# The end of an expert round: the gather of the next tokens moved between the last transpose and the last narrow step

### What is the reference?

```python
def moe_swiglu(h, router, we_gate, we_up, we_down):   # h: 1 x 256 x 1024
    logits = (h @ router).astype(jnp.float32)
    top_v, top_i = lax.top_k(logits, TOP_K)           # TOP_K = 2, N_EXPERTS = 8
    top_w = jax.nn.softmax(top_v, axis=-1)
    gates = jnp.sum(jax.nn.one_hot(top_i, N_EXPERTS, dtype=jnp.float32) * top_w[..., None], axis=-2)
    gates = gates.astype(h.dtype)
    out = jnp.zeros_like(h)
    for e in range(N_EXPERTS):
        out = out + gates[..., e:e + 1] * swiglu(h, we_gate[e], we_up[e], we_down[e])
    return out

def swiglu(h, w_gate, w_up, w_down):                  # 1024 -> 3584 -> 1024
    return (jax.nn.silu(h @ w_gate) * (h @ w_up)) @ w_down
```

### Which lines change?

TensorE's order at a round's end was gather, narrow(5), transpose of group 6, last narrow step. It becomes narrow(5), transpose of group 6, gather, last narrow step. ScalarE and VectorE take the last weight half, the last activations and the first two weight halves of the next round ahead of the gathered tokens, and the third half of the next round after them. No instruction is added or removed.

```diff
@@ TensorE
                     elif g < GROUPS - 1:
                         narrow(g - 1)
-                gather("next")
                 narrow(GROUPS - 2)
                 turn_act(GROUPS - 1)
+                gather("next")
                 narrow_last(GROUPS - 1)
                 c.leave()
@@ ScalarE
-                high(HALVES - 1)
+                high(HALVES)
+                act_high(GROUPS - 1)
+                high_next(AHEAD - 1)
                 for q in range(2):
                     act.wait_ge(*J.full("hgnext", q))
                     do(f(flat(hg_hi[:, 4 * q:4 * q + 4, :]), ps[J.bank("hgnext", q)][:, :], ACT.Copy), c.sig("gather_high", "next", q))
-                high(HALVES)
-                high_next(AHEAD - 1)
-                act_high(GROUPS - 1)
                 high_next(AHEAD)
                 c.leave()
@@ VectorE
-                low(HALVES - 1)
+                low(HALVES)
+                act_low(GROUPS - 1)
+                low(AHEAD - 1, next_)
                 gathered("next")
-                low(HALVES)
-                low(AHEAD - 1, next_)
-                act_low(GROUPS - 1)
                 low(AHEAD, next_)
                 c.leave()
```

### What did one profiled run look like?

One profiled execution on the slowest core, in us unless ns is written; L12 is line 12 of the kernel. 1 busy time (PEld: TensorE's weight loads), 2 busy tenths in 40 slices (PEclk: granted clock), 3 DMA queues, 4 the chain that ended last, 5 costly groups with the idle time before them and its releaser, 6 DMA issues.

```text
span 2167.6 us, 30224 instructions
## 1 busy us (share of the span) xinstructions
PE 2091.3 (96%) x10504; PEld 1705.3 (79%) x10504; DVE 1566.6 (72%) x2095; ACT 1251.7 (58%) x1624; POOL 17.8 (1%) x31
## 2 busy tenths in 40 slices
PE   7999998899999999999898999999999999999998
PEld 6687657759997768998656888888888888888887
DVE  6256535686664765553358989899898989989897
ACT  2221226644444364443346878788787878878786
POOL 0000000000000000001000000000000000000000
PEclk9999999999999999999999999999999999999999
DMA  9667644236553316553316999999899999989995
GB/s 309 167 232 258 242 175 150 93 100 213 178 200 98 106 58 212 179 186 114 117 59 219 372 338 361 364 334 376 322 381 331 363 345 356 379 320 381 330 363 211
DMA packets 272062, 536.14 MB, mean 247 GB/s; under 512 B 29156, under 2 KB 80877, under 8 KB 271725
## 3 DMA queue, kind: packets, MB, share of 16 engines
q1 hardware_dynamic: 266061, 527.54, 68.4%
q10 hardware_dynamic: 5072, 4.36, 0.8%
q0 software_dynamic: 848, 3.15, 0.4%
HBM read 531.87 MB, written 3.14 MB: 247 GB/s over the span
## 4 chain that ended last, share of the span: by engine, by line
PE 90%; DVE 5%; ACT 2%; DMA 1%; issue 1%; ACTq 0%; DVEq 0%; SPq 0%
PE sum L1523 12%; PE bank L719 9%; PE bank L1505 9%; PE bank L1507 9%; PE bank L1506 9%; PE sum L1164 6%; PE sum L781 6%; PE bank L1181 3%; PE bank L1183 3%; PE bank L1182 3%; PE bank L1457 1%; PE bank L735 1%; PE sum L1271 1%; PE bank L1491 1%; DMA relrow<-arena 1%
## 5 line engine op out<-in xcount | busy, mean ns | idle before, releaser
L2916 DVE TENSOR_TENSOR x_lo<-ring,x_hi 128x1024 fp32r<-128x1024 f32 x672 | 784.6, 1221 | 72.1 <-ACT x_hi L2065 47.2
L2065 ACT ACTIVATE x_hi<-ring 128x1024 fp32r<-128x1024 f32 x648 | 672.7, 1060 | 150.3 <-PE bank L1507 86.1
L1505 PE MATMUL bank<-x_hi,hg_hi 128*128 128x512 f32 x896 | 354.4, 396 | 1.2 <-DVE xtr L2874 1.2
L1507 PE MATMUL bank<-x_hi,hg_lo 128*128 128x512 f32 x896 | 349.5, 390 | 0.0
L1506 PE MATMUL bank<-x_lo,hg_hi 128*128 128x512 f32 x896 | 348.9, 389 | 0.0
L2273 DVE TENSOR_TENSOR w_lo<-ring,w_hi 128x1024 fp32r<-128x1024 f32 x130 | 158.0, 1225 | 114.7 <-ACT w_hi L1875 112.9
L719 PE MATMUL bank<-hT,ring 128*128 128x256 f32 x1024 | 231.2, 387 | 2.3 <-DVE hT L2160 2.3
L719 PEld LDWEIGHTS bank<-hT,ring 128*128 128x128 f32 x1024 | 198.5, 195 | 35.1 <-issue 7.5
L1875 ACT ACTIVATE w_hi<-ring 128x1024 fp32r<-128x1024 f32 x130 | 136.9, 1060 | 147.5 <-PE bank L1183 76.3
L1507 PEld LDWEIGHTS bank<-x_hi,hg_lo 128*128 128x128 f32 x896 | 168.1, 188 | 35.8
L1505 PEld LDWEIGHTS bank<-x_hi,hg_hi 128*128 128x128 f32 x896 | 168.4, 188 | 35.0 <-DVE xtr L2874 1.4
(11 more groups left out here) (481 smaller groups left out, 2844.5 us busy)
## 6 DMA issues: line engine op xcount, KB each, us to landing
ring<-in_sw_we_gate SPq DMA_DIRECT2D x114, 1024.0 KB, 6.8
ring<-in_sw_we_up SPq DMA_DIRECT2D x112, 1024.0 KB, 6.7
ring<-in_sw_we_down SPq DMA_DIRECT2D x112, 1024.0 KB, 6.9
ring<-in_w_in SPq DMA_DIRECT2D x36, 1024.0 KB, 7.5
ring<-in_w_ff SPq DMA_DIRECT2D x32, 1024.0 KB, 5.3
ring<-in_ada_w SPq DMA_DIRECT2D x24, 1024.0 KB, 7.2
ring<-in_w_out SPq DMA_DIRECT2D x12, 1024.0 KB, 7.3
ring<-in_cv_w_gate SPq DMA_DIRECT2D x11, 1024.0 KB, 5.1
```

Source lines behind the costliest of these rows:

```text
L1505: mm(ps[b][:, :], hg_hi[:, k, :], hi[:, cols], start=(k == 0), stop=False)
L1507: last = mm(ps[b][:, :], hg_lo[:, k, :], hi[:, cols], start=False, stop=(k == KC - 1))
L2065: go(f(x_hi[:, hp % MSLOTS, :], ring[:, s, lo:lo + PIECE // 2], ACT.Copy), c.sig("hi_ready", hp))
L2916: v.tensor_tensor(x_lo[:, hp % MSLOTS, :], ring[:, s, lo:lo + PIECE // 2], x_hi[:, hp % MSLOTS, :].bitcast(F32), ALU.subtract).then_inc(c. ...
```

### What were the times without the change?

| | before |
|---|---|
| runs, us | 2163.68, 2167.21, 2168.63 |
| median, us | 2167.21 |
| span of the profiled execution, us | 2167.6 |
| PE (TensorE matmul) busy | 2091.3 us, 96% |
| DVE (VectorE) busy | 1566.6 us, 72% |
| ACT (ScalarE) busy | 1251.7 us, 58% |
| x_lo splits of the rounds (L2916, DVE) | x672, mean 1221 ns |
| x_hi splits of the rounds (L2065, ACT) | x648, mean 1060 ns |
| HBM read | 531.87 MB, mean 247 GB/s over the span |

### What happened to the run time?

New time over old: 0.9961, so close to no change.

| | before | after |
|---|---|---|
| median, us | 2168.79 (10 runs) | 2160.99 (10 runs) |
| lowest to highest, us | 2163.68 to 2172.25 | 2155.57 to 2167.38 |
| ratio of the two | | 0.9961, 95% interval 0.995 to 0.9972 |
| span of the profiled execution, us | 2167.6 | 2156.9 |

What follows compares the result with a forecast made beforehand. The prediction took TensorE to set the pace in the expert rounds, busy 125.24 of 126.00 us. Its sum was 2167.2 - 6.1 = 2161.1 us; it forecast 2161.3 us, range 2159.0 to 2165.5.

Steps and rivals of the forecast that it cites:

- The gap closes: In front of each round's last narrow step: the gather covers ScalarE's copy, so TensorE's 0.76 us idle time goes.
- 8 x 0.76 = 6.1 us: Whole gain forecast: 0.76 us of TensorE idle time removed at each of 8 round ends, 6.1 us together.
- No new wait at the next round's start, by over 1.5 us: Next round's start: token copy, subtraction and two weight subtractions behind the gather, about 4 us, fit within about 5.6 us.
- The rival, in which tokens and weights queue up behind the late gather: Each round's start: TensorE waits 1.4 us, 0.64 us more than saved, giving 2172.3 us; chance of slower 0.04.
- The product of L2949 some 3 us early: Before the last transpose: its input product loses the gather's 3.5 us of room but is done some 3 us early.
- DMA has about 5 us of slack in a round: Expert rounds: DMA engines, at 0.96 share, should still feed a round shorter by 0.76 us.
- The milder rival: Expert rounds: DMA holds the period, gain returns as weight waits, time stays at 2167 us; chance of within 0.2% 0.20.

### Why the prediction came out right, and where its sum was short

**The main cause of the result.** The change moves the gather of the next tokens between the last transpose and the last step of narrow matmuls, the products with the down weights. At the end of each of the 8 expert rounds TensorE transposed the last activations and then stood idle for 0.76 us until ScalarE had copied them. With the change the gather of the next tokens lies over that hand-over, and the profile shows no idle time there. The first round end took 15.98 us before and takes 14.92 us after; over the stage of the rounds it is 8.28 us between the profiled executions, and the median fell from 2168.79 to 2160.99 us (ratio 0.9961, interval 0.995 to 0.9972).

**The forecast of 2161.3 us against 2160.99 us measured: the mechanism right, the closeness luck.** The prediction took 6.1 us from 2167.2 us, the median of three runs before. Ten runs put that kernel at 2168.79 us, 1.6 us higher, and the gain by the medians was 7.8 us, 1.7 us more than 6.1. The two errors cancel almost fully.

**"The gap closes": right, and it is most of the gain.** TensorE's 6.10 us of idle time in the stage went to nothing. With the gather left in its old place and only the transpose moved ahead of a narrow step, so that other matmuls covered the copy, the kernel took 2159.42 us against 2168.71 us (ratio 0.9955, 0.9938 to 0.9972). With the gather moved but the transpose still directly in front of the last narrow step, the gap was 0.95 us and the kernel took 2171.12 us against 2168.71 us (ratio 1.0012, 1.0001 to 1.0023). So the gain belongs to what stands between the transpose and its user, not to the place of the gather.

**"8 x 0.76 = 6.1 us": short by a quarter.** This term of the sum was under-sized; it measured 8 x 1.03 = 8.3 us in the traces: the 6.1 us of idle time, and 2.2 us by which TensorE's busy time fell in the stage, which the sum had at nothing. Two pieces make up these 2.2 us. First, the idle time of 0.76 us is counted from the end that the profile gives the last transpose, 0.60 us after the start of the four; but work that needn't wait starts 0.44 us after it (1274.01 to 1274.45), so 0.16 us of the transposes' tail is hidden as well. The Trainium skill, page "Perfetto Trace Analysis", section "Tensor Engine Instruction (MATMUL, LD_WEIGHTS)", says that the profiler's end of a matmul is estimated and not observed; the trace agrees in so far as the next start lies 0.16 us ahead of the stated end. (With only the transpose moved, the next start came after 0.36 us, but the gather ahead of it took 0.08 us longer; the two together took 3.93 us in both kernels.) Second, the second-to-last step of 24 narrow matmuls took 5.56 us behind the gather before, but 5.44 us directly behind other matmuls of its kind with the change (1268.57 to 1274.01), 0.12 us less; the last narrow step took 5.57 us behind the wait and 5.55 us behind the gather, so that its own start cost stayed. That is 0.76 + 0.16 + 0.12 = 1.04 us. The rows show where most of the 0.12 us lies: the first two narrow matmuls took 0.54 us behind the gather (1274.57 to 1275.11 before) and 0.45 us behind other matmuls of their kind (1268.57 to 1269.02 after). Why it is so stays open; that the kernel with only the transpose moved had one step of 5.56 and one of 5.44 us says that it is paid once, not twice, there too.

**"No new wait at the next round's start, by over 1.5 us": right, with more room than that.** The tokens were ready at 1280.59, 2.9 us before the next round began. VectorE's one weight subtraction behind them ended 1.54 us before it, and that one is for the round's third half piece, which TensorE reads from 1286.21 on, 4.3 us later. The prediction counted two weight subtractions behind the gather; the other had been done before the tokens. The rival, in which tokens and weights queue up behind the late gather, did not happen. ScalarE's and VectorE's orders had to change with TensorE's all the same. With TensorE's order changed alone the kernel took, in a single execution, 2209.56 us, far above that rival's 2172.3 us, with TensorE idle for 4.37 us in each round, and that in front of the last narrow step and not at the next round's start. The Trainium skill, page "PSUM — Partial Sum Buffer", section "Engine vs sequencer instructions", says that ScalarE's and VectorE's queues are strictly first in, first out; the trace agrees, with a ScalarE that stood idle for 6.54 us on a token copy, with the copy that TensorE needed five operations further on.

**"The product of L2949 some 3 us early": right.** It ended at 1270.56, and the transpose that reads it began at 1274.01, 3.45 us later.

**"DMA has about 5 us of slack in a round": right as far as it was used.** The prediction took a stretch of 126.00 us for the period of a round, which was 124.78 us before and is 123.73 us after; this changes neither the gap nor the sum. The DMA share in that stretch stayed at 0.96, TensorE's busy time in it went from 125.24 to 126.00 us, and no engine's wait in the stage is put down to a weight's landing. The milder rival, that the gain comes back as waits for weights, is out.

**How much a profile pair can say here.** The two profiled spans differ by 10.7 us, of which 2.5 us arose before the first round, in code without a change. The kernel with only the transpose moved shows the reverse: its first round's mark was 2.35 us later than before's, and its profiled execution was the slowest of its six. A change of 0.4% is read from marks around the stage that it acts in, and from medians of many runs, not from two spans.

### What carries over to other kernels?

Where the engine that sets the pace hands work to another engine and needs it back at once, look for independent work that is already in the program and put it in between. Here 3.5 us of gather did it, and 5.56 us of narrow matmuls did it as well, for a hand-over of 1.36 us from the transposes' start to the next step's. Move the other engines' instructions with it, since they work in order: the same reordering on TensorE alone cost 41 us instead of gaining 8. When sizing a gap, compare start to start with the same work unhindered, not the idle time alone: a gap shown as 0.76 us was worth 0.92 us, and the new neighbours of the moved work another 0.12 us.

### What did the runs show of the hardware that was not expected?

With TensorE's order changed alone, TensorE stood idle for 4.37 us in each round, and this gap cost more than its length. Ahead of it the granted clock was 1.00 under full work; in the first round, it was 0.59 on average over 3.3 us, with matmuls of 512 columns 0.43 us apart instead of 0.23, and the first twelve took 1.59 us longer. The gaps of 0.76 us before and 0.95 us in the kernel with only the gather moved left the clock at 1.00, and from the second matmul on the matmuls behind them stood 0.23 to 0.24 us apart. The Trainium skill, page "TensorE: Matmul & The Clock Gate", section "HAM oscillation — how this bites in real kernels", describes a loop whose waits let the clock fall to half, so that each burst starts slow; the trace agrees: the granted clock was 0.50 to 0.59 behind the gap in each of the 8 rounds, which cost 1.35 to 1.61 us each time, 11.8 us of the 40.85 us lost.
